# Row counts of 114 to 127 for eight of the 32 experts in a mixture-of-experts step

**Trace summary.** One profiled execution on the slowest core, in us unless ns is written; L12 is line 12 of the kernel. 1 busy time (PEld: TensorE's weight loads), 2 busy tenths in 40 slices (PEclk: granted clock), 3 DMA queues, 4 the chain that ended last, 5 costly groups with the idle time before them and its releaser, 6 DMA issues.

```text
span 2517.7 us, 55446 instructions
## 1 busy us (share of the span) xinstructions
PE 2456.1 (98%) x23576; PEld 2092.8 (83%) x23576; DVE 926.0 (37%) x2571; ACT 628.8 (25%) x1635; POOL 484.4 (19%) x475
## 2 busy tenths in 40 slices
PE   9999999999989999999999999999999999999998
PEld 4555568766666545999999999999999999999996
DVE  2132255377665444242222223233233332223233
ACT  1212131267665233111111111111111111111110
POOL 0000021100000123123322232223232232222121
PEclk9999999999999999999999999999999999999999
DMA  6000063240002724967887878889889999999997
GB/s 218 14 26 15 24 189 92 67 166 1 2 1 95 200 101 137 352 225 257 264 271 263 283 259 295 279 287 309 302 303 327 309 336 322 333 320 334 320 331 267
DMA packets 270951, 534.75 MB, mean 212 GB/s; under 512 B 31504, under 2 KB 82936, under 8 KB 270621
## 3 DMA queue, kind: packets, MB, share of 16 engines
q1 hardware_dynamic: 226652, 474.88, 53.1%
q0 software_dynamic: 33664, 48.71, 8.7%
q10 hardware_dynamic: 10384, 7.58, 1.1%
HBM read 492.75 MB, written 43.48 MB: 213 GB/s over the span
## 4 chain that ended last, share of the span: by engine, by line
PE 63%; DMA 2%; DVE 0%; issue 0%; POOL 0%; ACT 0%; SPq 0%; POOLq 0%; ACTq 0%; DVEq 0%
PE first_out L2495 24%; PE first_out L2498 14%; PE eo L2495 12%; PE eo L2498 7%; PE eo L2352 2%; PE first_out L2352 2%; DMA cache_rows<-summed_rows 0%; DMA summed_rows<-window_rows,row_index_cur 0%; DMA out_xp<-w_up 0%; DMA slot_tokens_gates<-token_gate_s,dest_s 0%; PE first_out L2430 0%; PE etp L2376 0%; POOL summed_rows L2289 0%; PE erp L2398 0%; SPq L2258 0%
## 5 line engine op out<-in xcount | busy, mean ns | idle before, releaser
L2837 DVE TENSOR_SCALAR window_rows<-first_out,b_up_cur 128x128 f32<-128x128 f32 (+19 forms) x256 | 93.7, 366 | 954.4 <-PE first_out L2495 596.2
L2289 POOL DMA_INDIRECT summed_rows<-window_rows,row_index_cur x149 | 235.3, 1579 | 1033.5 <-ACT window_rows L2614 997.6
L2495 PE MATMUL eo<-rg_oret,mixT 128*128 128x176 f32 (+16 forms) x2304 | 303.3, 294 | 0.0
L2495 PE MATMUL first_out<-rg_oret,cache_rows 128*128 128x176 f32 (+16 forms) x2304 | 302.8, 294 | 0.0
L2495 PE MATMUL first_out<-rg_oret,w_up 128*128 128x176 f32 (+16 forms) x2304 | 302.7, 294 | 0.0
L2495 PEld LDWEIGHTS eo<-rg_oret,mixT 128*128 128x128 f32 x2304 | 301.3, 190 | 0.2
L2495 PEld LDWEIGHTS first_out<-rg_oret,cache_rows 128*128 128x128 f32 x2304 | 300.8, 190 | 0.2 <-issue 0.2
L371 PE MATMUL zp<-w_in,xnT 128*128 128x512 f32 (+3 forms) x816 | 299.6, 523 | 1.3 <-DMA w_in<-in_w_mem_kv 1.3
L2495 PEld LDWEIGHTS first_out<-rg_oret,w_up 128*128 128x128 f32 x2304 | 300.8, 190 | 0.0
L2628 ACT ACTIVATE window_rows<-window_rows 128x128 f32<-128x128 f32 (+19 forms) x256 | 82.4, 322 | 845.5 <-DVE window_rows L2837 845.5
L371 PEld LDWEIGHTS zp<-w_in,xnT 128*128 128x128 f32 x816 | 146.7, 190 | 132.6 <-issue 114.6
(11 more groups left out here) (547 smaller groups left out, 2480.1 us busy)
## 6 DMA issues: line engine op xcount, KB each, us to landing
cache_rows<-in_w_up SPq DMA_DIRECT2D x64, 2048.0 KB
w_up<-in_w_up SPq DMA_DIRECT2D x64, 2048.0 KB
mixT<-in_w_down SPq DMA_DIRECT2D x64, 2048.0 KB, 7.9
w_in<-in_w_in SPq DMA_DIRECT2D x3, 2048.0 KB, 11.8
x<-in_x_prompt SPq DMA_DIRECT2D x8, 512.0 KB, 3.9
w_up<-in_x_prompt SPq DMA_DIRECT2D x8, 512.0 KB, 3.4
summed_rows<-window_rows SPq DMA_DIRECT2D x8, 512.0 KB, 2.7
h_rows<-h SPq DMA_DIRECT2D x8, 512.0 KB, 3.6
```

Of the source, the lines that this page charges most:

```text
L2289: nc.gpsimd.indirect_dma_start(out=acc_quarters, out_offset=at_rows(index(a)), in_=ysb[:, a, :], in_offset=None, compute_op=ALU.add).then_ ...
L2495: return nc.tensor.matmul(out, weights, rows_in, start=start, stop=stop)
L2837: V.tensor_scalar(gl[:, b, :N], up[b][:, 0, :N], bu[:, c:c + 1], LIMIT, ALU.add, ALU.min).then_inc(s_gl, 1)
```

**Old kernel.**

| what | before |
|---|---|
| median of three runs | 2520.88 us |
| profiled execution, its time | 2519.34 us |
| span of its profile | 2517.7 us |
| TensorE matmul busy | 2456.1 us, 98% |
| VectorE, ScalarE, GpSimd busy | 37%, 25%, 19% |
| TensorE in the chain that ended last | 63% |
| gathers of rows / scatter-adds of rows | 153 / 149 |

**Task.**

```python
def _moe(h, w_router, b_router, w_up, b_up, w_down, b_down):
    logits = (h @ w_router) + b_router
    top_val, top_idx = lax.top_k(logits, TOP_K)
    gate = jax.nn.softmax(top_val, axis=-1).reshape(-1)
    ...
    def expert_block(args):
        xblk, e = args
        up = xblk @ w_up[e] + b_up[e]
        x_glu = jnp.minimum(up[..., :D_FF], SWIGLU_LIMIT)
        x_lin = jnp.clip(up[..., D_FF:], -SWIGLU_LIMIT, SWIGLU_LIMIT)
        act = x_glu * jax.nn.sigmoid(SWIGLU_ALPHA * x_glu) * (x_lin + 1.0)
        return act @ w_down[e] + b_down[e]
    ...
    return jax.ops.segment_sum(yb, slot_tok, num_segments=T + 1)[:T]
```

**Patch.** The widths of places 20 to 29 are taken from two falling lines; places 30 and 31 stay at 128. The vector code that decides which experts overflow gets the same formula. Order of the experts, weights, `PAIRED` (132) and `OB` (128) are the same.

```diff
-WIDTHS = tuple(max(min(CAP, 180 - 4 * r), 168 - 2 * r, P) for r in range(NE))
-NWIDE = sum(w > P for w in WIDTHS)
+WIDTHS = tuple(max(min(CAP, 180 - 4 * r), 168 - 2 * r, min(P, 149 - r, 201 - 3 * r), P if r >= NE - 2 else 0) for r in range(NE))
...
-                link(V.tensor_scalar(cap, cap, float(P), None, ALU.max))
+                V.tensor_scalar(over, st, -1.0, 149.0, ALU.mult, ALU.add)
+                link(V.tensor_scalar(inc, st, -3.0, 201.0, ALU.mult, ALU.add))
+                link(V.scalar_tensor_tensor(out=over, in0=over, scalar=float(P), in1=inc, op0=ALU.min, op1=ALU.min))
+                link(V.tensor_scalar(inc, st, float(NE - 2), float(P), ALU.is_ge, ALU.mult))
+                link(V.tensor_tensor(over, over, inc, ALU.max))
+                link(V.tensor_tensor(cap, cap, over, ALU.max))
                 link(V.tensor_tensor(over, k.cnt[:], cap, ALU.subtract))
```

**Outcome.** New time over old: 0.9947, so faster.

The changed kernel takes 2509.63 us (median of five, 2502.12 to 2511.24) against 2521.39 us before (five, 2518.85 to 2524.14): a ratio of 0.9947, 95% interval 0.9936 to 0.9959. A second comparison, with the same file, gave 0.9941 (0.9920 to 0.9962).

A forecast was written before the change was run, and what follows sets the result against it. TensorE was taken to bound the experts' stage; 48 fewer rows at 0.32 us each give 15.4 us, with perhaps 1 us lost to late weights. Forecast 2506 us, range 2503 to 2514.

The forecast's parts named there:

- TensorE sets the pace: Experts' stage: TensorE busy all 42.00 us of every 42 us window of 128-row experts, 63% of the chain's span.
- a row costs 0.32 us an expert: Expert products on TensorE: 0.105 us a row for a third of them, 0.32 us for the whole, continuing below 128.
- The sum of 15.4 us: Eight experts at places 22 to 29: 48 rows fewer at 0.32 us each, all on the path.
- No floor by weight loads: Expert matmuls: loads split over two column halves take 31 ns a record, far under today's 54, so no floor.
- one short group elsewhere in the kernel: A burst of eight records with split loads: 3.6/8 - 0.234 = 0.22 us for seven, 31 ns a record.
- DMA as a floor of about 40 us an expert: Experts' weight traffic: DMA busy 0.95 of a 42 us expert, so about 40 us is its floor.
- late weights absorbed at a loss of perhaps 1 us: Last narrowed experts: each 4 MB weight load has some 14 us to spare, so perhaps 1 us lost.
- the last four experts below the 40 us by 6 us together: Last four narrowed experts, at 40.2, 39.2, 38.3 and 37.3 us, fall below DMA's floor by 6 us together.
- Overflow as the way to slower: An expert exceeding its new width runs one end block: 42 us products, 13 weights, 26 sums, to 2587 us; slower 0.11.

**Why the prediction was right.**

The change takes 48 rows from eight of 32 experts, and the main cause of the gain is TensorE's moving rows: the experts' stage, from its first product to the last matmul, fell from 1493.25 to 1478.30 us, 14.95 us or 0.311 us a row, in a time that fell from 2521.39 to 2509.63 us (0.9947). With the new row counts in the matmuls alone the stage was 1478.49 us and the time 0.9944 of that before; with them in VectorE and ScalarE alone, 1493.14 us and 0.9999.

- **TensorE sets the pace and a row costs 0.32 us an expert, below 128 as above: right.** The slope was read off groups of 132, 130 and 128 rows. Below 128 a third of an expert's products fell from 14.3 to 12.9 us at 114 rows, the same 0.1 us a row. The sum of 15.4 us measured 14.95, 0.31 us a row.
- **No floor by weight loads, since they are split into column halves: right.** The forecast took it from one short group elsewhere in the kernel, 31 ns a record against 106 for whole loads. With the narrowed products loading whole columns again, every expert from 127 to 114 rows cost the same 112 ns a record, and the stage rose to 1501.08 us, above that of the kernel before. Split, 114 rows take (12.9 - 0.261)/255 = 50 ns a half record, 99 ns for the two halves. With 96 rows they still follow the line, at (5.50 - 0.25)/127 = 41 ns inside an unbroken run of 128. That the load is what takes the 112 ns was not shown apart from the product; that the split removes this floor was. The Trainium skill, "TensorEngine Tiling (Array Packing)", section "Key Properties", says that different tiles can load weights and multiply in parallel; this pair of runs agrees.
- **DMA as a floor of about 40 us an expert, with late weights absorbed at a loss of perhaps 1 us: the outcome was right, the floor mis-sized.** It was worked out as 0.95, DMA's busy share, of 42 us, as if a share of 1.00 were the most. DMA went on to 1.03 and 361 GB/s in the last narrow experts, of which the narrowest took 37.7 us. With three quarters of their down weights left out DMA fell to about 0.8, and the stage was the same 1478.29 us; so not even the 1 us allowed for was lost. The forecast also had the last four experts below the 40 us by 6 us together; its own 40.2, 39.2, 38.3 and 37.3 us give 5.2, and the trace has 40.5, 39.6, 38.6 and 37.7, which give 4.1.
- **Overflow as the way to slower: it did not happen.** The forecast's price for an expert with more rows than its new width was one more block of products at the end. TensorE has 23576 matmul records before and after, and between its last one and the end of the span lie 13.1 us (12.6 before), no room for another block.
- **2506 forecast, 2509.63 measured: most of the rest is not the experts'.** The time fell by 11.76 us, 3.2 us less than the stage of the profiled executions; the stage itself missed the forecast by 0.45 us. In two profiles of the changed kernel, of executions of 2502.12 and 2509.36 us, the stage was 1478.30 and 1478.29 us, while its start lay at 1008.96 and 1017.63 us. Over all eight profiles the start lay between 1008.96 and 1020.12 us, with products ahead of it that no run altered; so a forecast for this kernel carries several microseconds of spread from stages that it doesn't speak of. Of the other executions near 2510 us there is no trace. Four further executions of the same kernel had a median of 2506.89 us, so whether the forecast is hit within 1 or 4 us is luck.

**What to carry to other kernels.**

Before counting on fewer moving rows, find out whether the weight load or the rows set the record's spacing: look in the same trace for a group with few rows, and compare whole loads with split ones. Read the price of a row from groups of neighbouring sizes, taking off one latency per burst, and check it on the stage's own start and end, since whole times here spread by 9 us over one kernel's executions. The same split that takes the weight floor away doubles the number of instructions, which may be the next floor (this was read from a trace, not shown).

**What was not expected of the hardware.**

With 96 rows in the matmuls of the eight experts, 256 rows fewer than before, the experts' stage fell by 41.25 us and not by the 80 us that 0.311 us a row would give. TensorE paused for 0.3 to 1.3 us, 38 times, and from one pause to the next there were always 128 matmul records or two or three times as many (within a record or two); 128 of them and their weight loads are 256 instructions, one 16 KB instruction packet. With these pauses an expert of 768 records took 36.9 us. The change's narrowest expert, of 114 rows, takes 37.7 us (from the start of its first product at 2405.22 us to that of the next expert at 2442.91), just above that time, and shows no pauses: TensorE is busy for 41.97 of 42.00 us. That the pauses are instruction fetch is read from where they stand, not shown by a run that changes it; nor is it known whether they need DMA as busy as it was there (a share of 1.04 to 1.06).

The share of DMA that the profile prints is no ceiling at 1.00: it stood at 1.03 with the change, and at 1.06 with 96 rows, where 377 GB/s moved.
